# RG-LRU gate products as pairs of 64-row matmuls, both gates side by side, in a hybrid attention and recurrence block

## What was changed

The gate weights are laid out so that a 64-row half holds the columns of both gates: [Wa | Wx] for the first half, [Wx | Wa] for the second. Each half of the rows is a matmul of its own, with 64 rows and 128 columns; the first half writes to ps_s, the second to ps_b. A tile has twelve gate matmuls as before. They now run in one block, which waits for the keys' low parts. Each sigmoid becomes two of 64 partitions. The keys' low parts are made earlier in tiles 0 and 7.

```diff
@@ ScalarE
                 def gate_r_sigmoid(i):
-                    act.wait_ge(s_gp, 2 * i + 1)
-                    nc.scalar.activation(r_t, ps_s[:, :], ACT.Sigmoid, bias=par("ba", i)).then_inc(s_r, 1)
+                    act.wait_ge(s_gp, i + 1)
+                    for rows, of in ((ROWS_0, ps_s), (ROWS_1, ps_b)):
+                        nc.scalar.activation(r_t[rows, :], of[rows, :], ACT.Sigmoid, bias=par("ba", i, rows)).then_inc(s_r, 1)
 
                 def gate_i_sigmoid(i):
-                    act.wait_ge(s_gp, 2 * i + 2)
-                    nc.scalar.activation(i_t[:, :], ps_s[:, :], ACT.Sigmoid, bias=par("bx", i)).then_inc(s_i, 1)
+                    act.wait_ge(s_gp, i + 1)
+                    for rows, of, at in ((ROWS_0, ps_s, ROWS_1), (ROWS_1, ps_b, ROWS_0)):
+                        nc.scalar.activation(i_t[rows, :], of[at, :], ACT.Sigmoid, bias=par("bx", i, at)).then_inc(s_i, 1)
...
                 queries_one(i)
                 after(("xr", i))
-                gate_r_sigmoid(i)
                 keys_hi(i)
                 pv_half(a)
                 probs_hi(b)
+                gate_r_sigmoid(i)
                 gate_i_sigmoid(i)
@@ VectorE
                 after(("k", 0))
+                keys_lo(0)
                 forget_sums()
...
                 after(("gr", 0))
-                keys_lo(0)
...
                 after(("xr", i))
+                keys_lo(i)
                 pv_sum(a)
                 probs_lo(b)
                 lo_until(LAST[f2] + 1)
                 merge_bias(f2)
                 lo_until(LAST[f2] + 2)
                 pv_sum(b)
-                lo_until(LAST["wr", 2])
-                keys_lo(i)
                 lo_until(LAST["wr", 4])
@@ TensorE
-                def gates(i, g):
-
-                    if g == 0:
-                        pe.wait_ge(s_xclo, i + 1)
-                        pe.wait_ge(s_gwlo, i + 1)
-                        if i:
-                            pe.wait_ge(s_exp, 2 * i)
-                    else:
-                        pe.wait_ge(s_r, i + 1)
+                def gates(i):
+
+                    pe.wait_ge(s_xclo, i + 1)
+                    pe.wait_ge(s_gwlo, i + 1)
+                    pe.wait_ge(s_klo, 2 * i + 2)
+                    if i:
+                        pe.wait_ge(s_exp, 2 * i)
                     for b in range(2):
                         cols = slice(b * BANK, (b + 1) * BANK)
                         for p, (w, z) in enumerate(((gw_hi, xc_hi), (gw_hi, xc_lo), (gw_lo, xc_hi))):
-                            last = mm(ps_s[:, cols], w[:, g, :], z[:, cols], start=(p == 0), stop=(p == 2))
+                            for rows, to in ((ROWS_0, ps_s), (ROWS_1, ps_b)):
+                                last = mm(to[:, cols], w[rows, :], z[rows, cols], start=(p == 0), stop=(p == 2))
                     last.then_inc(s_gp, 1)
...
                     if f2[0] == "v":
                         values(f2[1], 0)
-                    gates(i, 0)
+                    gates(i)
                     if f1 in TURNED:
                         turn_chunk(f1)
                     if f2[0] == "v":
                         values(f2[1], 1)
-                        gates(i, 1)
                         values(f2[1], 2)
                         values(f2[1], 3)
                     else:
                         chunk(f2)
-                        gates(i, 1)
...
                 tile_part("k", i, ps_b, KT // 2, KT)
-                gates(i, 0)
                 pe.wait_ge(s_xrz, i + 1)
                 pv(a)
                 chunk(f2, 0, KT // 2)
                 turn_probs(b)
-                gates(i, 1)
+                gates(i)
                 chunk(f2, KT // 2, KT)
                 pv(b)
@@ layout of the gate weights
-    gate_w = np.ascontiguousarray(np.stack([one["rg_wa"], one["rg_wx"]], axis=2).reshape(CT, P, 2, HD))
+    pairs = np.stack([one["rg_wa"], one["rg_wx"]], axis=2).reshape(CT, 2, HD, 2, HD)
+    gate_w = np.ascontiguousarray(np.stack([pairs[:, 0], pairs[:, 1, :, ::-1]], axis=1).reshape(CT, P, P))
```

More of the change, by code:

```diff
@@ L44 @@
 R_PRM = {name: n for n, name in enumerate(PRM)}
+ROWS_0, ROWS_1 = slice(0, HD), slice(HD, P)
 TILES = [TT - 2, TT - 1] + list(range(TT - 2))
@@ L155, in build @@
         stage = sb("stage", [P, BANK])
-        gw_hi = sb("gw_hi", [P, 2, P], f32r)
-        gw_raw = sb("gw_raw", [P, 2, P])
-        gw_lo = sb("gw_lo", [P, 2, P], f32r)
+        gw_hi = sb("gw_hi", [P, P], f32r)
+        gw_raw = sb("gw_raw", [P, P])
+        gw_lo = sb("gw_lo", [P, P], f32r)
         half = sb("half", [P, 2 * P])
@@ L325, in _ @@
                 pool.dma_start(valid_b[:, :], valid.to_broadcast([P, SEQ])).then_inc(s_validb, 16)
-                pool.wait_ge(s_zero, 5)
+                pool.wait_ge(s_zero, 4)
                 pool.dma_start(c_d[2], pad_mask.to_broadcast([HEADS, SEQ])).then_inc(s_c_out, 16)
@@ L343, in gate_weights @@
                 def gate_weights(i):
-                    if i == 0:
-                        pool.wait_ge(s_zero, 5)
-                    else:
+                    if i:
                         pool.wait_ge(s_gwlo, i)
-                    for b in range(2):
-                        rows = slice(b * HD, (b + 1) * HD)
-                        pool.dma_start(gw_raw[rows, :, rows], gate_w[i, rows, :, :]).then_inc(s_gw, 16)
+                    pool.dma_start(gw_raw[:, :], gate_w[i]).then_inc(s_gw, 16)
                 pool.wait_ge(s_xn, TT)
@@ L375, in _ @@
                         keys_other_half(i)
-                    pool.wait_ge(s_i, i + 1)
+                    pool.wait_ge(s_i, 2 * i + 2)
                     nc.gpsimd.tensor_tensor(i_t[:, :], i_t[:, :], xc[:, :], ALU.mult).then_inc(s_ix, 1)
@@ L509, in conv_first @@
                     act.wait_ge(s_xrz, i + 1)
-                    act.wait_ge(s_zero, 6)
+                    act.wait_ge(s_zero, 5)
                     if i:
@@ L517, in conv_hi @@
                     nc.scalar.activation(xc_hi[:, :], xc[:, :], ACT.Copy).then_inc(s_xchi, 1)
-                    act.wait_ge(s_gw, 32 * (i + 1))
-                    nc.scalar.activation(gw_hi[:, :, :], gw_raw[:, :, :], ACT.Copy).then_inc(s_gwhi, 1)
+                    act.wait_ge(s_gw, 16 * (i + 1))
+                    nc.scalar.activation(gw_hi[:, :], gw_raw[:, :], ACT.Copy).then_inc(s_gwhi, 1)
                 def gate_r_sigmoid(i):
-                    act.wait_ge(s_gp, 2 * i + 1)
-                    nc.scalar.activation(r_t, ps_s[:, :], ACT.Sigmoid, bias=par("ba", i)).then_inc(s_r, 1)
+                    act.wait_ge(s_gp, i + 1)
+                    for rows, of in ((ROWS_0, ps_s), (ROWS_1, ps_b)):
+                        nc.scalar.activation(r_t[rows, :], of[rows, :], ACT.Sigmoid, bias=par("ba", i, rows)).then_inc(s_r, 1)
                 def gate_i_sigmoid(i):
-                    act.wait_ge(s_gp, 2 * i + 2)
-                    nc.scalar.activation(i_t[:, :], ps_s[:, :], ACT.Sigmoid, bias=par("bx", i)).then_inc(s_i, 1)
+                    act.wait_ge(s_gp, i + 1)
+                    for rows, of, at in ((ROWS_0, ps_s, ROWS_1), (ROWS_1, ps_b, ROWS_0)):
+                        nc.scalar.activation(i_t[rows, :], of[at, :], ACT.Sigmoid, bias=par("bx", i, at)).then_inc(s_i, 1)
                 def decay_tanh(i):
-                    act.wait_ge(s_r, i + 1)
+                    act.wait_ge(s_r, 2 * i + 2)
                     nc.scalar.activation(s_t, r_t, ACT.Tanh, scale=rgk[:, 1, i:i + 1]).then_inc(s_tanh, 1)
@@ L592, in _ @@
                 act.wait_ge(s_c_out, 48)
-                act.wait_ge(s_zero, 5)
+                act.wait_ge(s_zero, 4)
                 for h in range(2):
@@ L750, in _ @@
                     nc.vector.memset(q_one[r0:r0 + HD, h, :].bitcast(u32), 0).then_inc(s_zero, 1)
-                nc.vector.memset(gw_raw[:, :, :], 0.0).then_inc(s_zero, 1)
                 dve.wait_ge(s_zero, 4)
@@ L880, in conv_lo @@
                     dve.wait_ge(s_gwhi, i + 1)
-                    nc.vector.tensor_tensor(gw_lo[:, :, :], gw_raw[:, :, :], gw_hi[:, :, :].bitcast(f32), ALU.subtract).then_inc(s_gwlo, 1)
+                    nc.vector.tensor_tensor(gw_lo[:, :], gw_raw[:, :], gw_hi[:, :].bitcast(f32), ALU.subtract).then_inc(s_gwlo, 1)
                 def keys_lo(i):
@@ L1181, in scores @@
                         pe.wait_ge(s_qone, 2 * i + 2)
-                        pe.wait_ge(s_i, i + 1)
+                        pe.wait_ge(s_i, 2 * i + 2)
                         if i == 0:
@@ L1209, in pv @@
                     if u == HEADS - 3:
-                        pe.wait_ge(s_i, CT)
+                        pe.wait_ge(s_i, 2 * CT)
                     if u >= HEADS - 2:
@@ L1271, in _ @@
                 chunk(("q", 0))
-                gates(0, 0)
+                gates(0)
                 chunk(("gr", 0), 0, KT // 2)
@@ L1275, in _ @@
                 chunk(("gr", 0), KT // 2, KT)
-                gates(0, 1)
                 pe.wait_ge(s_fdve, 1)
@@ L1419, in lay_out @@
```

(2 more changed lines are left out.)

## The program it belongs to

```python
xc = causal_depthwise_conv(x_r, conv_w[l], conv_b[l])
xb = xc.reshape(bsz, seq, RNN_BLOCKS, RNN_BLOCK_W)          # 16 blocks of 64
r = jax.nn.sigmoid(jnp.einsum('bsgi,gij->bsgj', xb, rg_wa[l]).reshape(bsz, seq, D_RNN) + rg_ba[l])
i = jax.nn.sigmoid(jnp.einsum('bsgi,gij->bsgj', xb, rg_wx[l]).reshape(bsz, seq, D_RNN) + rg_bx[l])
y_r = rg_lru(xc, r, i, rg_lambda[l])   # a = sigmoid(lam)^(8 r); h = a h + sqrt(1 - a^2) (i x)
```

## The kernel as it stood

| | |
|---|---|
| median of 3 runs | 518.48 us |
| profiled execution, slowest core (core 7) | span 523.1 us |
| clock, cores 0 to 3 (median) | 0.968, span 510.9 us |
| clock, cores 4 to 7 (median) | 0.917, span 521.6 us |
| TensorE matmul busy | 471.8 us (90%) |
| VectorE busy | 347.9 us (67%) |
| ScalarE busy | 302.6 us (58%) |
| GpSimd busy | 111.6 us (21%) |

### Profiler output for the unedited kernel

How to read it: one execution, slowest core, us unless ns; L and a number is a source line. 1 busy time by engine, 2 the same in 40 slices (tenths; PEclk the granted TensorE clock), 3 DMA queues, 4 the chain that set the end, 5 groups by cost and what they waited for, 6 DMA issues and landing times. The chain is left out here.

```text
span 523.1 us, 6325 instructions; the slowest of 8 cores (509.3 to 523.1 us)
## 1 busy us (share of the span) xinstructions
PE 471.8 (90%) x2456; PEld 402.3 (77%) x2456; DVE 347.9 (67%) x424; ACT 302.6 (58%) x376; POOL 111.6 (21%) x94
## 2 busy tenths in 40 slices
PE   1699998989989999999899999999999999699265
PEld 1699887778868899888688998877899988477144
DVE  3666676849854981568669643964993566888882
ACT  2764625963878496148576561658486338768321
POOL 2523030330004004000050040004002101633820
PEclk9988888888888899999899999998999999989679
DMA  6923317751390120213810202084120213998101
GB/s 198 326 73 111 97 41 230 219 130 42 87 310 11 43 81 1 85 43 104 299 46 5 80 22 73 35 246 158 46 63 20 87 40 85 305 292 268 58 40 41
DMA packets 17610, 59.39 MB, mean 114 GB/s; under 512 B 2764, under 2 KB 2764, under 8 KB 17580
## 3 DMA queue, kind: packets, MB, share of 16 engines
q1 hardware_dynamic: 14624, 52.50, 31.6%
q0 software_dynamic: 2800, 6.40, 4.7%
q10 hardware_dynamic: 156, 0.08, 0.1%
HBM read 54.39 MB, written 0.72 MB: 105 GB/s over the span
## 5 line engine op out<-in xcount | busy, mean ns | idle before, releaser
L737 DVE TENSOR_TENSOR w_lo<-w_lo_f,w_hi 128x1024 fp32r<-128x1024 f32 x70 | 88.6, 1285 | 29.7 <-ACT w_hi L398 29.4
L398 ACT ACTIVATE w_hi<-w_lo_f 128x1024 fp32r<-128x1024 f32 (+2 forms) x81 | 82.5, 1045 | 31.3 <-DMA w_lo_f<-in_slabs 27.5
L1165 PE MATMUL ps_x<-w_hi,h_hi 128*128 128x256 f32 (+1 forms) x224 | 64.7, 289 | 0.0
L1166 PE MATMUL ps_x<-w_lo,h_hi 128*128 128x256 f32 (+1 forms) x224 | 64.2, 287 | 0.0
L1167 PE MATMUL ps_x<-w_hi,h_lo 128*128 128x256 f32 (+1 forms) x224 | 64.2, 287 | 0.0
L912 DVE TENSOR_REDUCE mx<-ps_s 128x1 f32<-128x1024 f32 x16 | 19.5, 1220 | 38.6 <-PE ps_s L1194 38.5
L1166 PEld LDWEIGHTS ps_x<-w_lo,h_hi 128*128 128x128 f32 x224 | 43.8, 196 | 0.3
L1165 PEld LDWEIGHTS ps_x<-w_hi,h_hi 128*128 128x128 f32 x224 | 43.8, 196 | 0.2
L1167 PEld LDWEIGHTS ps_x<-w_hi,h_lo 128*128 128x128 f32 x224 | 43.7, 195 | 0.0
L1124 PE MATMUL ps_a<-h_hi,w_hi 128*128 128x512 f32 x128 | 42.3, 413 | 0.9 <-DVE w_lo L737 0.9
L1124 PE MATMUL ps_b<-h_hi,w_hi 128*128 128x512 f32 x128 | 42.5, 414 | 0.0
(11 more groups left out here) (246 smaller groups left out, 1086.0 us busy)
## 6 DMA issues: line engine op xcount, KB each, us to landing
w_lo_f<-in_slabs SPq DMA_DIRECT2D x78, 512.0 KB, 5.2
k_hi<-k_hi POOLq DMA_DIRECT2D x16, 256.0 KB, 6.7
h_lo_f<-in_slabs SPq DMA_DIRECT2D x4, 1024.0 KB, 9.0
xc<-in_x SPq DMA_DIRECT2D x2, 512.0 KB, 5.8
p_t_f<-in_x SPq DMA_DIRECT2D x2, 512.0 KB, 17.3
merge<-in_b_merge POOLq DMA_DIRECT2D x2, 512.0 KB, 5.6
w_lo_f<-in_slabs SPq DMA_DIRECT2D x2, 408.0 KB, 11.6
xpad<-in_x SPq DMA_DIRECT2D x1, 512.0 KB, 5.0
```

Of the source, the lines that this page charges most:

```text
L398: nc.scalar.activation(w_hi[:, m % RING_HI, 0:width(m)], w_lo_f[:, m % RING_LO, 0:width(m)], ACT.Copy).then_inc(s_whi, 1)
L737: nc.vector.tensor_tensor(w_lo[:, m % RING_LO, 0:width(m)], w_lo_f[:, m % RING_LO, 0:width(m)], w_hi[:, m % RING_HI, 0:width(m)].bitcast(f ...
L1165: mm(dst, h_hi[:, kt, tok], whi[:, cols], start=(kt == 0), stop=False)
L1166: mm(dst, h_hi[:, kt, tok], wlo[:, cols], start=False, stop=False)
```

## Expected

TensorE was taken to bound the middle of the kernel. The terms, -1.5 + 3 - 1 - 1.4 - 1.6 + 1, summed to about -1.5 us, giving 517.0 us, with a range of 509 to 525 us.

## Measured

The edit cost 3.3% of the run time.

The changed kernel takes 536.05 us (median of 4 runs, 534.34 to 542.93) beside 518.18 us before: 1.0329 times as long, interval 1.0280 to 1.0377. By the two medians that is 17.9 us, by the ratio 17. On cores 0 to 3 the median span was 510.9 us before and is 530.1 us now.

A forecast was written before the change was run, and what follows sets the result against it.

The forecast's parts named there:

- The strongest way to a loss: Gates: pairs do not overlap, gates keep 22 us, stalls add about 7 us: 525 us; slower by over 1% given 0.25.
- That the pairs run at once: Gate matmuls: if each pair streams at once, a tile's gates take 1.4 us and 11 us fall away over eight tiles.
- draining the array where its shape changes: TensorE between array shapes: draining costs perhaps 1 us in all.
- The stall: Before the gates: they wait for VectorE's two key residues, 2.85 us where there was no stall.
- a loss of about 1 us each: Three tiles with a value filler: the stall outweighs the pairing, a loss of about 1 us each.
- Tiles 1, 3 and 5: Tiles with merge, query or gate fillers: stall takes over weight-residue waits of up to 2.1 us, gain about 0.5 us each.
- Tile 7, the tail and the start: Last tile gains 1.4 us; tail sheds 2.60 us of key residues, perhaps 1 us paid back; tile 0 gains about 1 us.
- time taken from TensorE's queue counts almost in full: Middle, 100 to 440 us: TensorE is busy nearly without a gap, so time added or taken there counts almost in full.

## Afterwards

### Why the prediction was wrong

Forecast was 517.0 us, in a range of 509 to 525, as the sum of a small gain and a small loss; the changed kernel took 536.05 us, 17.9 more than before by the medians. The strongest way to a loss, at 525 us, was that the pairs would not overlap. They do overlap, and the loss came by another way and was larger.

**The main cause.** The gates' second half now goes to the bank pair that holds the keys, so the gate products wait until VectorE has taken the keys' low parts. TensorE stands idle for 2.7 to 4.1 us in each of six tiles, 18.9 us on the slowest core. That wait put alone into the kernel before made it 2.3% slower (531.21 us). The changed kernel with the gates only moved behind the second value group in the three value tiles (2, 4 and 6, whose filler work is value columns) was 1.05% slower than before in place of 3.29%, and those tiles together were 12.3 us shorter.

**That the pairs run at once: right.** The two 64-row products start 0 to 0.07 us apart. The Trainium skill, "TensorE: Matmul & The Clock Gate", Part 3 (Packing small matmuls), says that products in different row groups run concurrently, a few nanoseconds apart; the trace agrees that they are concurrent, with up to 70 ns between them. The gain was sized at 11 us, less 1 us for draining the array where its shape changes: a tile's gates take 1.60 us in place of 2.76 at the upper clock, so 1.16 us a tile and 9.3 us in all, close to the 10 of the forecast. Twelve products at the pace of 0.23 us a pair would take 1.38 us; 0.22 us more lie at the two ends: from the first pair to the second it is 0.30 us, and from the last pair to the next product 0.38. Over eight tiles that is 1.8 us, not 1. The Trainium skill, "TensorEngine Tiling (Array Packing)", Key Properties, says that a change of tiling mode drains TensorE; the longer last gap agrees with that, while the first one also comes behind the idle time.

**The stall: right in size, wrong in what follows it.** 2.85 us was forecast for a value tile, and 2.85 us was measured. The step that failed is "a loss of about 1 us each" for the three value tiles: they lost 4.5, 5.5 and 3.8 us. Even the bare difference is 2.85 + 0.15 of resuming - 1.16 = 1.8 us. Two things were missing. Tile 2 on core 1 shows them; it went from 54.5 to 59.3 us:

```
stall before the gates (8.77 us from the first value product to the gates, 5.76 before)   +3.0
gates (1.60 us against 2 x 1.38)                                                          -1.2
value, recurrent-input and score products behind them, at the lower clock                 +1.5
longer wait for the recurrent input and the turned probabilities, ahead of the values     +1.4
sum of the unrounded terms                                                                +4.8
```

The third line is the granted clock. After the idle time of this tile TensorE was granted 0.52, the 1.2 GHz level, between 191.0 and 194.5 us (core 3), and the value products took 0.41 us in place of 0.28. With the idle time filled by products whose result is thrown away, the gates starting no earlier, they kept 0.28 us and the value tiles were 5.7 us shorter in sum. The fall did not follow every stall: behind that of tile 3 on the same core, 3.18 us, the clock stayed at 1.00. The fourth line goes with the half sigmoids, which cost as much as whole ones (1.11 and 1.12 us): the kernel before with nothing but half sigmoids showed the same wait (4.1 us against 0.8) and took 1.25% longer, and with nothing but the wait for the keys it stayed at 0.9 us. Part of that 1.25% is a wait between the two gates which the changed kernel does not have, so it is no measure of their share in it.

**Tiles 1, 3 and 5: right in kind.** A gain of 0.5 us each was forecast, since the stall would take over waits for weight residues. They changed by +1.6, +0.5 and -0.4 us although each has a stall of 3 to 4 us: the waits were taken over in tiles 3 and 5. In tile 1 the wait is the longest, 4.1 us, and was sized from the other tiles.

**Tile 7, the tail and the start: wrong.** A gain of 3 us was forecast for tile 7 and the tail: 1.4 from the gates, 2.6 from the keys' low parts leaving VectorE's queue in the tail, less 1. Tile 7 became 1.1 us longer, and the rest behind it was unchanged, 61.3 us against 61.2. All four half sigmoids now come behind the gates, with a table load of 1.28 us ahead of them, and the second head's products with the values wait 2.0 us more for them, the branch products 3.0 in place of 1.7 us for the merge values. The second of these waits is 2.9 us in the kernel before with half sigmoids alone, so it goes with them. In the tail TensorE still waited 10.3 us for the last recurrent states (10.2 before), so VectorE's freed 2.6 us moved nothing there. Up to the first scores 1 us of gain was forecast and 1.4 us of loss measured, but runs with the same instructions there took from 105.4 to 107.2 us, against 105.8 before, so that this term is not settled.

**The terms against each other.** The forecast was -1.5 us and the pieces of the trace give +18.1. Of the 19.6 us between them 10.8 lie in the value tiles, 4.2 in tile 7 and behind it, 3.2 in tiles 1, 3 and 5 and 2.4 in the start, less the 1 us that was set apart for draining, which the tiles' own figures contain.

**What stays open.** Behind all the terms stood that time taken from TensorE's queue counts almost in full, and over the whole kernel no run bears that out. With the gates late in all six tiles neither the stall nor its lower clock is left in the value tiles and the pairs save 9.3 us of TensorE's time, yet the kernel took 0.79% longer than before: on core 3 TensorE waited 20.9 us for the low parts of the weights, against 7.2. With the gates late in the value tiles alone it took 1.05% longer, and these tiles were 1.5 us longer than before, with a longer wait for the recurrent input (4.2 us in sum against 0.8). What of these waits comes from the shorter gates, from their place in the queue and from the half sigmoids was not measured. No run with the products truly one after the other exists, so the worth of the pairs rests on the length of the gate blocks and on single tiles such as tile 2 with the gates late, where all waits are those of before: 53.5 us against 54.4 on core 3.

### What to carry to other kernels

When a packed matmul needs a second accumulator, ask first who holds that bank, and when the holder's last reader ends: compare that time with the start of the matmul in the trace, and move the matmul before changing its shape. Time on a bounding engine is not lost one for one: here 2.85 us of idle TensorE was followed by 3.5 us at the lower granted clock, so that a stall cost more than its length. And it is not gained one for one either: the 9.3 us that the pairs saved did not shorten the kernel in any run. Halving the partitions of a ScalarE instruction did not halve its time (1.11 us for 64 partitions, 1.12 for 128), so that splitting the gates' output over two banks by partitions doubled ScalarE's work of reading it.

### What the runs showed of the hardware that was not expected

Matmuls of different row halves did not keep the order of the program among each other. With three products of rows 0 to 63 queued ahead of three of rows 64 to 127, the first of the later three began 0.01 us after the first of all (289.12 and 289.11 us), and twelve products took 1.60 us, the same as with the halves alternating. The Trainium skill, "TensorE: Matmul & The Clock Gate", Part 3, calls the matmuls' order strict, without reordering; within one half this trace agrees with that, between the halves it does not, and here the measurement decides.

Filling a wait of 2.9 us with 12 products that nobody reads made the changed kernel faster by 5.7 us in its value tiles: the idle time itself did not become shorter, only the clock behind it stayed at the upper level.
